# Expert weights in 2 MiB transfers instead of 1 MiB, with plain second-norm rows and two banks for the combine

## The chip, the cores and the metric

The kernel runs on one core of a Trainium2 chip. The metric is the device time of one execution in microseconds, the median of three runs. TensorE is PE in the rows (PEld is its weight load), VectorE is DVE, ScalarE is ACT, GpSimd is POOL, SyncE is SP; SPq is SP's sequencer, which issues the DMAs.

## The reference, cut to what matters

One layer of a streaming encoder over 384 tokens (256 prompt tokens and 8 x 16 decode tokens), width 1024: a combined projection, a pooling branch and a sparse-attention branch, an output projection, and then a mixture of experts, which is where the change lies:

```
h2 = rmsnorm(x, norm2_g)                                  # 384 x 1024
logits = h2 @ w_router + b_router                         # 32 experts, top 4, softmax gates
for each expert e, for the tokens that chose it:
    gu = h2 @ w_gate_up[e] + b_gate_up[e]                 # 1024 -> 2 x 1024
    g = min(gu[:, :1024], 7); u = clip(gu[:, 1024:], -7, 7)
    y = (g * sigmoid(1.702 g) * (u + 1)) @ w_down[e] + b_down[e]
    x[token] += gate * y
```

All in float32. Each expert has 8 MiB of w_gate_up and 4 MiB of w_down; the 32 experts have 384 MiB.

## The kernel before, in words

Each engine has its program written out, tied to the others by semaphores. The prologue (projection, attention, pooling, output projection) ends with the residual sum, the second norm (`second_norm`, L907), the transposes of h2 (L1342, L1346, L1353's inputs) and routing (L1353 to L1379), which yields for each expert the rank of its tokens.

The experts then go by in 16 turns of two experts, a = 0 and 1, which share TensorE's columns (64 token slots each). One turn of TensorE, `turn`:
- gate-up: eight contraction steps j. Step j takes one unit of each of the two experts and multiplies four blocks of 512 columns per expert into banks 0 to 3 (16 instructions, as a float32 matmul is two). 
- `combine`, behind step j = 1: six matmuls (12 instructions, L1416) spread the rows y of the turn before over the tokens; DVE adds each to x (`add_rows`, L990).
- `turn_back` (L1423) transposes gate and up; ACT and DVE make aT from them. Between these, `gather` (L1389), two halves of 24 instructions, collects the next turn's tokens: h2 is the stationary operand, the one-hot `pick` the moving one.
- down: two halves of four steps (L1471), behind a_ready, into banks 4 and 5; between the halves pickg is transposed (L1482).

The weights come as a stream of 1 MiB units (`STREAM`: 24 units a turn, 16 of gate-up and 8 of w_down; `LOADS` = 48 for two turns), 128 partitions x 2048 float32. In gate-up a partition p holds rows 8p to 8p + 7 of the matrix, and a unit is one of these rows: 8 KiB in one run in HBM. To match, h2 is written by `second_norm` with its columns permuted, so that slice c of 128 columns holds the columns 8p + c. A unit of w_down is two rows of each partition, 8 KiB in one run too.

SP issues the stream (`load`, L373) in order. There are `DEPTH` = 16 slots, ten in `near` and six in `ring`, the buffer of the prologue's weights, and for the first units only two `EXTRA` slots above. The first 18 units wait for the prologue: for mix_ready, for the ring's `released`, and the last two for h2_ready, since their place is also that of the norm's scratch. From unit 18 on SP waits for `unit_used`, which TensorE raises by 2 after each gate-up step, in the middle and at the end of each down half. The end of the stream is like its middle. After the last down projection TensorE combines once more (L1495), DVE adds, and SP writes x out (L402).

Of the kernel before, what the change touches and what calls it, by code (L numbers as in the profile page):

```python
# [14 lines left out]
P = 128  # L15
D = 1024
# [27 lines left out]
DEPTH = 16  # L44
EXTRA = 2
LOADS = 48
SCOL = 2048
# [9 lines left out]
STREAM = [(b, j, a) for b in range(2) for j in range(12) for a in range(2)]  # L57
GU_STEPS = 8
# [59 lines left out]
def build(nc, I, O):  # L118
    keep = ExitStack()
    with keep:  # L120
# [87 lines left out]
        near = at("near", 0, [P, 12, SCOL])  # L208
# [68 lines left out]
        g2_in, brow_in = sem("g2_in"), sem("brow_in")  # L277
        rank_moved, last_rows, x_done = sem("rank_moved"), sem("last_rows"), sem("x_done")
        slot_in = [sem(f"slot_in{q}") for q in range(DEPTH + EXTRA)]
# [19 lines left out]
        def place(k, first):  # L299

            return k if first and k < DEPTH + EXTRA else (k - EXTRA) % DEPTH

        def slot_of(k, first):

            q = place(k, first)
            if 10 <= q < DEPTH:
                return ring[:, q - 10, :]
            return near[:, q if q < 10 else q - 6, :]
# [18 lines left out]
        def _(sp):  # L327
# [33 lines left out]
            def source(k, group):  # L361

                b, j, a = STREAM[k]
                if j < GU_STEPS:
                    return bass.AP(gu_t, group * (4 * D * 2 * FF) + ((2 * b + a) * (D * 2 * FF) + j * 2 * FF),
                                   [[KC * 2 * FF, P], [1, SCOL]])
                h, m = divmod(j - GU_STEPS, 2)
                return bass.AP(dn_t, group * (4 * FF * D) + ((2 * b + a) * (FF * D) + h * (FF // 2) * D + 2 * m * D),
                               [[4 * D, P], [1, SCOL]])

# [6 lines left out]
            for k in range(DEPTH + EXTRA):  # L377
                if 10 <= k < DEPTH:
                    sp.wait_ge(released, PRO_UNITS - RING + (k - 10) + 1)
                if k == DEPTH:  # L380
                    sp.wait_ge(sumsq2, NT)
                    sp.wait_ge(h2_ready, NT)
                load(k, 0, True)
            sp.wait_ge(route_ready, 1)
            turns = turns_of(sp)
            for k in range(DEPTH + EXTRA, LOADS):
                sp.wait_ge(unit_used, k - DEPTH - 1 if k < 2 * DEPTH + EXTRA else k - DEPTH + 1)
                load(k, 0, True)
# [331 lines left out]
        def _(dve):  # L720
# [274 lines left out]
            def turn(it, lap, b, group, following, final):  # L995
# [10 lines left out]
                for q in range(6):  # L1006
                    add_rows(nth(6, q + 1), q // 2, q % 2, 4 + (q + 2) % 4, y_added)
# [44 lines left out]
        def _(pe):  # L1052
# [287 lines left out]
            for c in range(6):  # L1340
                for t in range(2):
                    T.transpose(bank[c][:, t * P:(t + 1) * P], h2[:, t, c * P:(c + 1) * P], ident)  # L1342
            pe.wait_ge(h2_ready, NT)
            for c in range(KC):
                for t in range(2 if c < 6 else 0, NT):
                    last = T.transpose(bank[c][:, t * P:(t + 1) * P], h2[:, t, c * P:(c + 1) * P], ident)  # L1346
                last.then_inc(h2_turned, 1)
# [49 lines left out]
            def turn(it, lap, b, first, final):  # L1397
# [5 lines left out]
                def unit_ready(k):  # L1403

                    q = place(k, first)
                    pe.wait_ge(slot_in[q], 16 if first and k < DEPTH + EXTRA else (it * 3 + (3 * lap + (k - EXTRA) // DEPTH + 1)) * 16)
# [20 lines left out]
                for j in range(GU_STEPS):  # L1427
                    if j == 0:
                        pe.wait_ge(xt_ready, nth(2, 1))
                    k = 24 * b + 2 * j  # L1430
                    for a in range(2):
                        unit_ready(k + a)
                    for n in range(4) if j < KC - 1 else (0, 2, 1, 3):
                        for a in range(2):
                            last = T.matmul(bank[n][64 * a:64 * a + 64, :], xT[:, j, 64 * a:64 * a + 64],  # L1435
                                            slot_of(k + a, first)[:, 512 * n:512 * n + 512], start=(j == 0), stop=(j == KC - 1))
                        if j == KC - 1:
                            last.then_inc(gu_done, 1)
                            if n == 1:
                                pe.wait_ge(gu_copied_a, nth(3, 1))  # L1440
                                turn_back(0)
# [19 lines left out]
                for h in range(2):  # L1461
                    pe.wait_ge(a_ready, nth(2, h + 1))
                    for c in range(4):
                        k = 24 * b + 16 + 4 * h + 2 * (c // 2)
                        if c % 2 == 0:
                            for a in range(2):
                                unit_ready(k + a)
                        for n in range(2):
                            for a in range(2):
                                o = D * (c % 2) + 512 * n  # L1470
                                last = T.matmul(bank[4 + n][64 * a:64 * a + 64, :], aT[:, 4 * h + c, 64 * a:64 * a + 64],  # L1471
                                                slot_of(k + a, first)[:, o:o + 512],
# [3 lines left out]
                        if c == 1:  # L1476
                            last.then_inc(unit_used, 2)
# [53 lines left out]
```

## Time and profile before

| | us |
|---|---|
| median of three runs | 1380.16 (1377.71 to 1383.67) |
| profiled execution, its own time | 1383.67 |
| its span, first to last instruction | 1381.9 |
| first expert matmul (L1435) | 444.08 |
| PE busy | 1279.9 |
| DMA packets of the SP queue | 69,440, 434.94 MB |

The span is the time between the first and the last instruction; the 1.8 us around it are start and end of the execution. The profile is of one execution, the slowest of the three runs. Of the span, 444 us lie ahead of the experts and 938 belong to them. A busy PE is not PE at its peak, and the sum of busy times says little about what bounds a stage; the rows below are chosen by stage.

### The profile page before, as it was taken

To read this page: it belongs to the slowest core of one execution; us is meant where nothing else is said; L and a number is where in the kernel's file an instruction comes from. 1 tells how busy PE (TensorE), PEld (TensorE's weight loads), DVE (VectorE), ACT (ScalarE), POOL (GpSimd) and SP (SyncE) were. 2 spreads that over 40 slices of the span, in tenths; PEclk is the share of its full clock that TensorE was granted. 3 is DMA by queue.
4 is the path that set the end of the run, shared out by engine and by line. 5 is a ranking of instruction groups with operands and counts; after the bars stand their busy time and mean duration, and the time that the engine had idled before them with its cause. 6 is when DMAs were issued, how large, how long until landed. Compare 5 with 4: busy or idle time off the path is not lost.

```text
span 1381.9 us, 14891 instructions
## 1 busy us (share of the span) xinstructions
PE 1279.9 (93%) x5759; PEld 603.7 (44%) x5759; DVE 329.3 (24%) x590; ACT 179.0 (13%) x361; POOL 34.0 (2%) x37
## 2 busy tenths in 40 slices
PE   5999996889888999999999999899999999999997
PEld 3435453765447434344343443434434343443433
DVE  1057004132131322123122221212312122221213
ACT  3121112130111001011010110101101010110101
POOL 4000004000000000000000000000000000000000
PEclk9999999889996999999999999999999999999999
DMA  9131231031663999999999999999999999999996
GB/s 319 61 122 62 95 122 61 1 130 61 272 248 119 385 392 420 420 420 420 421 421 421 421 421 421 421 421 421 421 420 422 421 421 421 421 421 420 420 421 282
DMA packets 73904, 443.28 MB, mean 321 GB/s; under 512 B 8163, under 2 KB 9963, under 8 KB 24206
## 3 DMA queue, kind: packets, MB, share of 16 engines
q1 hardware_dynamic: 69440, 434.94, 76.9%
q10 hardware_dynamic: 3198, 4.89, 1.0%
q0 software_dynamic: 1232, 2.97, 0.7%
q8 instruction: 24, 0.39, 0.1%
q14 instruction: 10, 0.08, 0.0%
HBM read 439.24 MB, written 3.53 MB: 320 GB/s over the span
## 4 chain that ended last, share of the span: by engine, by line
PE 55%; DMA 21%; SPq 4%; DVE 1%; issue 1%; ACT 1%; DVEq 0%; PEldq 0%; POOL 0%
PE bank L1435 17%; PE bank L1471 14%; DMA near<-in_w_gate_up 10%; DMA ring<-in_w_gate_up 8%; PE bank L1389 6%; SPq L373 4%; PE bank L1333 3%; PE bank L1273 3%; PE bank L1416 3%; PE bank L1423 3%; DMA ring<-in_w_down 2%; PE bank L1353 1%; DMA ring<-in_w_branch_pool 1%; PE bank L1285 1%; PE bank L1255 1%
## 5 line engine op out<-in xcount | busy, mean ns | idle before, releaser
L1435 PE MATMUL bank<-near,xT 128*64 128x512 f32 x1280 | 286.3, 595 | 19.0 <-DMA near<-in_w_gate_up 15.6
L1435 PE MATMUL bank<-ring,xT 128*64 128x512 f32 x768 | 172.3, 596 | 17.4 <-DMA ring<-in_w_gate_up 10.5
L1435 PEld LDWEIGHTS bank<-near,xT 128*64 128x64 f32 x1280 | 96.1, 137 | 199.5 <-issue 198.4
L1083 PE MATMUL bank<-ring,hT 128*128 128x512 f32 (+1 forms) x384 | 160.8, 579 | 1.2 <-DMA ring<-in_w_in 0.8
L990 DVE TENSOR_TENSOR x<-x,bank 128x512 f32<-128x512 f32 x102 | 70.2, 688 | 371.0 <-PE bank L1416 369.7
L1471 PE MATMUL bank<-near,aT 128*64 128x512 f32 x656 | 145.7, 595 | 1.8 <-DVE aT L1032 1.8
L1435 PEld LDWEIGHTS bank<-ring,xT 128*64 128x64 f32 x768 | 55.3, 137 | 126.7 <-issue 125.7
L1083 PEld LDWEIGHTS bank<-ring,hT 128*128 128x128 f32 x384 | 72.9, 191 | 85.1 <-issue 81.1
L690 ACT ACTIVATE gu<-bank 128x512 f32<-128x512 f32 x48 | 28.7, 597 | 555.0 <-PE bank L1435 555.0
L1389 PE MATMUL bank<-pick,h 128*128 128x128 f32 x768 | 93.2, 279 | 2.7 <-DVE pick L980 2.7
L1389 PEld LDWEIGHTS bank<-pick,h 128*128 128x128 f32 x768 | 90.8, 196 | 3.2 <-DVE pick L980 3.2
L1416 PE MATMUL bank<-y,back 128*128 128x512 f32 x192 | 86.7, 601 | 0.0
L1471 PEld LDWEIGHTS bank<-near,aT 128*64 128x64 f32 x656 | 45.5, 137 | 88.3 <-issue 85.3
L1471 PE MATMUL bank<-ring,aT 128*64 128x512 f32 x368 | 82.5, 596 | 1.6 <-DMA ring<-in_w_down 1.6
L1015 DVE COPY gu<-bank 128x512 f32<-128x512 f32 x16 | 11.1, 692 | 304.2 <-PE bank L1435 304.2
L1416 PEld LDWEIGHTS bank<-y,back 128*128 128x128 f32 x192 | 35.2, 190 | 51.3 <-issue 51.3
L1471 PEld LDWEIGHTS bank<-ring,aT 128*64 128x64 f32 x368 | 25.4, 137 | 47.8 <-issue 46.9
L1423 PEld LDWEIGHTS bank<-cst,gu 128*128 128x128 f32 x256 | 34.4, 209 | 26.0 <-issue 26.0
L1333 PE MATMUL bank<-ring,mixT 128*128 128x512 f32 x96 | 43.1, 612 | 2.5 <-DMA ring<-in_w_out 2.5
L1423 PE MATMUL bank<-cst,gu 128*128 128x128 f32 x256 | 41.7, 296 | 0.0
L701 ACT ACTIVATE y<-bank 128x512 f32<-128x512 f32 x31 | 18.5, 597 | 96.7 <-PE bank L1471 96.7
L1333 PEld LDWEIGHTS bank<-ring,mixT 128*128 128x128 f32 x96 | 18.8, 197 | 26.2 <-issue 26.2
(249 smaller groups left out, 794.0 us busy)
## 6 DMA issues: line engine op xcount, KB each, us to landing
near<-in_w_gate_up SPq DMA_DIRECT2D x160, 1024.0 KB, 26.4
ring<-in_w_gate_up SPq DMA_DIRECT2D x96, 1024.0 KB, 26.2
near<-in_w_down SPq DMA_DIRECT2D x82, 1024.0 KB, 26.5
ring<-in_w_down SPq DMA_DIRECT2D x46, 1024.0 KB, 26.2
ring<-in_w_in SPq DMA_DIRECT2D x16, 1024.0 KB, 8.0
ring<-in_w_out SPq DMA_DIRECT2D x4, 1024.0 KB, 5.9
ring<-in_cache_k SPq DMA_DIRECT2D x2, 1024.0 KB, 6.7
ring<-in_cache_v SPq DMA_DIRECT2D x2, 1024.0 KB, 6.7
```

The costliest lines, as they stand in the source:

```text
L373: sp.dma_start(slot_of(k, first), source(k, group)).then_inc(slot_in[place(k, first)], 16)
L690: A.activation(gu[:, 512 * q:512 * q + 512], bank[q][:, :], ACT.Copy).then_inc(gu_copied_a, 1)
L701: A.activation(y[:, 512 * q:512 * q + 512], bank[4 + q][:, :], ACT.Copy).then_inc(rows_ready, 1)
L990: V.tensor_tensor(x[:, t, 512 * h:512 * h + 512], x[:, t, 512 * h:512 * h + 512], bank[b][:, :], ALU.add).then_inc(done, 1)
L1083: last = T.matmul(bank[3 * (m % 2) + t][:, 0:w], hT[:, c, t * P:(t + 1) * P], ring[:, u % RING, (c % 4) * w:(c % 4 + 1) * w], start=(c == ...
L1273: return T.matmul(bank[b][:, :], src[:, c, t * P:(t + 1) * P], ring[:, (u0 + c // 2) % RING, o:o + 512], start=(c == 0), stop=(c == 3))
L1333: last = T.matmul(bank[6 + m % 2][:, :], mixT[:, c, t * P:(t + 1) * P], ring[:, (wo_u + c // 2) % RING, o:o + 512], start=(c == 0), stop=( ...
L1389: last = T.matmul(bank[6 + half][:, c * P:(c + 1) * P], h2[:, t, (4 * half + c) * P:(4 * half + c + 1) * P], pick[:, t, :, :].rearrange("p ...
L1416: T.matmul(bank[4 + (q + 2) % 4][:, :], back[:, t, :], y[:, 512 * h:512 * h + 512], start=True, stop=True).then_inc(y_part, 1)
L1423: last = T.transpose(bank[q][:, c * P:(c + 1) * P], gu[:, c0:c0 + 509:4], ident)
L1435: last = T.matmul(bank[n][64 * a:64 * a + 64, :], xT[:, j, 64 * a:64 * a + 64], slot_of(k + a, first)[:, 512 * n:512 * n + 512], start=(j ...
L1471: last = T.matmul(bank[4 + n][64 * a:64 * a + 64, :], aT[:, 4 * h + c, 64 * a:64 * a + 64], slot_of(k + a, first)[:, o:o + 512], start=(h ...
```

## The change

- The unit becomes 2 MiB: 128 partitions x 4096 float32, 16 KiB in one run. `SCOL` is 4096, `DEPTH` 8, `LOADS` 24, `GU_STEPS` 4; near has six slots of 16 KiB, ring holds three, and the one extra slot is near[5]. Bytes in SBUF are the same.
- A gate-up step waits for two 2 MiB units, does the two rows r of each (32 instructions), and releases both behind them. `combine` stands behind step 0, which is the same place in the arithmetic. A down half waits for its whole pair and releases it at its end.
- The last pair of w_down is issued as four pieces of 1 MiB, with semaphores `last_in`, and the last down half waits for them in two steps.
- `second_norm` writes h2 in plain order, and the transposes and the gathers read it with a step of eight elements (`h2[:, t, c::KC]`).
- `combine` uses banks 6 and 7 in place of 4 to 7, so that from the third matmul on each waits for the add two before it.

```diff
-DEPTH = 16
-EXTRA = 2
-LOADS = 48
-SCOL = 2048
+DEPTH = 8
+LOADS = 24
+SCOL = 2 * 2048
...
-STREAM = [(b, j, a) for b in range(2) for j in range(12) for a in range(2)]
-GU_STEPS = 8
+STREAM = [(b, j, a) for b in range(2) for j in range(6) for a in range(2)]
+GU_STEPS = 4
...
-        near = at("near", 0, [P, 12, SCOL])
+        near = at("near", 0, [P, 6, SCOL])
...
+        last_in = [sem(f"last_in{q}") for q in range(4)]
...
-            return k if first and k < DEPTH + EXTRA else (k - EXTRA) % DEPTH
+            return k if first and k <= DEPTH else (k - 1) % DEPTH
...
-            if 10 <= q < DEPTH:
-                return ring[:, q - 10, :]
-            return near[:, q if q < 10 else q - 6, :]
+            if q in (5, 6, 7):
+                return ring[:, 2 * (q - 5):2 * (q - 5) + 2, :].rearrange("p a n -> p (a n)")
+            return near[:, min(q, 5), :]
...
-                    return bass.AP(gu_t, group * (4 * D * 2 * FF) + ((2 * b + a) * (D * 2 * FF) + j * 2 * FF),
+                    return bass.AP(gu_t, group * (4 * D * 2 * FF) + ((2 * b + a) * (D * 2 * FF) + 2 * j * 2 * FF),
                                    [[KC * 2 * FF, P], [1, SCOL]])
-                h, m = divmod(j - GU_STEPS, 2)
-                return bass.AP(dn_t, group * (4 * FF * D) + ((2 * b + a) * (FF * D) + h * (FF // 2) * D + 2 * m * D),
-                               [[4 * D, P], [1, SCOL]])
+                return bass.AP(dn_t, group * (4 * FF * D) + ((2 * b + a) * (FF * D) + (j - GU_STEPS) * (FF // 2) * D + row * D),
+                               [[4 * D, P], [1, rows * D]])
...
-            for k in range(DEPTH + EXTRA):
-                if 10 <= k < DEPTH:
-                    sp.wait_ge(released, PRO_UNITS - RING + (k - 10) + 1)
-                if k == DEPTH:
+            for k in range(DEPTH + 1):
+                if 5 <= k < 8:
+                    sp.wait_ge(released, PRO_UNITS - RING + 2 * (k - 5) + 2)
+                if k == 8:
                     sp.wait_ge(sumsq2, NT)
                     sp.wait_ge(h2_ready, NT)
                 load(k, 0, True)
...
-            for k in range(DEPTH + EXTRA, LOADS):
-                sp.wait_ge(unit_used, k - DEPTH - 1 if k < 2 * DEPTH + EXTRA else k - DEPTH + 1)
+            for k in range(DEPTH + 1, LOADS):
+                sp.wait_ge(unit_used, k - DEPTH if k <= 2 * DEPTH else k - DEPTH + 1)
...
-            for k in range(LOADS):
+            for k in range(LOADS - 2):
                 sp.wait_ge(unit_used, turns * LOADS + (LOADS + k - DEPTH + 1))
                 load(k, PAIRS_E // 2 - 1, False)
+            sp.wait_ge(unit_used, turns * LOADS + (2 * LOADS - DEPTH))
+            for piece in range(2):
+                for a in range(2):
+                    k = LOADS - 2 + a
+                    sp.dma_start(slot_of(k, False)[:, piece * 2 * D:(piece + 1) * 2 * D],
+                                 source(k, PAIRS_E // 2 - 1, 2, 2 * piece)).then_inc(last_in[2 * piece + a], 16)
...
-                V.scalar_tensor_tensor(h2[:, t, :].rearrange("p (c q) -> p q c", c=KC), x[:, t, :].rearrange("p (q c) -> p q c", c=KC),
-                                       rsx[:, t:t + 1], g2row[:, :].rearrange("p (q c) -> p q c", c=KC), ALU.mult, ALU.mult).then_inc(h2_ready, 1)
+                V.scalar_tensor_tensor(h2[:, t, :], x[:, t, :], rsx[:, t:t + 1], g2row[:], ALU.mult, ALU.mult).then_inc(h2_ready, 1)
...
-                    add_rows(nth(6, q + 1), q // 2, q % 2, 4 + (q + 2) % 4, y_added)
+                    add_rows(nth(6, q + 1), q // 2, q % 2, 6 + q % 2, y_added)
...
-                        last = T.matmul(bank[6 + half][:, c * P:(c + 1) * P], h2[:, t, (4 * half + c) * P:(4 * half + c + 1) * P],
+                        last = T.matmul(bank[6 + half][:, c * P:(c + 1) * P], h2[:, t, 4 * half + c::KC],
...
-                        if q >= 4:
-                            pe.wait_ge(y_added, nth(6, q - 3))
-                        T.matmul(bank[4 + (q + 2) % 4][:, :], back[:, t, :], y[:, 512 * h:512 * h + 512],
+                        if q >= 2:
+                            pe.wait_ge(y_added, nth(6, q - 1))
+                        T.matmul(bank[6 + q % 2][:, :], back[:, t, :], y[:, 512 * h:512 * h + 512],
...
-                    for n in range(4) if j < KC - 1 else (0, 2, 1, 3):
-                        for a in range(2):
-                            last = T.matmul(bank[n][64 * a:64 * a + 64, :], xT[:, j, 64 * a:64 * a + 64],
-                                            slot_of(k + a, first)[:, 512 * n:512 * n + 512], start=(j == 0), stop=(j == KC - 1))
+                    for r in range(2):
+                        w = 2 * j + r
+                        for n in range(4) if w < KC - 1 else (0, 2, 1, 3):
+                            for a in range(2):
+                                last = T.matmul(bank[n][64 * a:64 * a + 64, :], xT[:, w, 64 * a:64 * a + 64],
+                                                slot_of(k + a, first)[:, 2 * FF * r + 512 * n:2 * FF * r + 512 * n + 512],
+                                                start=(w == 0), stop=(w == KC - 1))
...
-                    if j < KC - 1:
+                    if j < GU_STEPS - 1:
                         last.then_inc(unit_used, 2)
-                    if j == 1:
+                    if j == 0:
                         combine()
...
+                    k = 12 * b + 8 + 2 * h
+                    split = final and h == 1
+                    if not split:
+                        for a in range(2):
+                            unit_ready(k + a)
                     for c in range(4):
-                        k = 24 * b + 16 + 4 * h + 2 * (c // 2)
-                        if c % 2 == 0:
+                        if split and c % 2 == 0:
                             for a in range(2):
-                                unit_ready(k + a)
+                                pe.wait_ge(last_in[c + a], 16)
...
-                        if c == 1:
-                            last.then_inc(unit_used, 2)
```

## Rows read from the trace of the kernel before

**Rows 1.** The page: span, GB/s by slice, queues: packets, MB, share.

```profile
span 1381.9 us, 14891 instructions
...
GB/s 319 61 122 62 95 122 61 1 130 61 272 248 119 385 392 420 420 420 420 421 421 421 421 421 421 421 421 421 421 420 422 421 421 421 421 421 420 420 421 282
...
q1 hardware_dynamic: 69440, 434.94, 76.9%
...
q8 instruction: 24, 0.39, 0.1%
```

**Rows 2.** Windows by stage: busy us of each engine, clock, DMA share, GB/s.

```profile
1020.00:1140.00 120.00, 112.82 (x547) 48.05 (x544) 26.35 (x44) 11.83 (x22) 0.00 (x0) 1.00 1.01 421
```

**Rows 3.** The chain that ended last, in order: start, us, what.

```profile
500.12 7.09 PE bank L1435 x32
...
781.39 7.09 PE bank L1435 x32
...
870.60 2.80 PE bank L1435 x12
...
875.76 2.68 PE bank L1389 x24
...
990.18 2.79 PE bank L1435 x12
```

**Rows 4.** Waits of PE, 840 to 1300 us: total, times, longest.

```profile
PE bank L1435 <- DMA near<-in_w_gate_up: 12.4, 12, 1.3
...
PE bank L1435 <- PE bank L1471: 3.1, 5, 1.0
```

**Rows 5.** Timeline of PE, last turn: start, us, instruction, [idle before].

```profile
1348.89 2.79 PE L1435 MATMUL bank<-near,xT 128*64 128x512 f32 x12 [1.33 <-DMA near<-in_w_gate_up]
...
1356.85 7.09 PE L1471 MATMUL bank<-near,aT 128*64 128x512 f32 x32 [1.82 <-DVE aT L1032]
...
1369.69 3.65 PE L1471 MATMUL bank<-ring,aT 128*64 128x512 f32 x16 [1.25 <-DMA ring<-in_w_down]
```

**Rows 6.** Windows at the experts' start: us, clock, DMA share, GB/s.

```profile
448.00:450.00 2.00, 1.00 0.66 156
458.00:462.00 4.00, 1.00 0.58 186
490.00:494.00 4.00, 1.00 0.62 227
```

**Rows 7.** Timeline of SP's sequencer, first issues after routing.

```profile
447.78 13.17 SPq L373 DMA_DIRECT2D near<-in_w_down  x6
...
492.15 8.63 SPq L373 DMA_DIRECT2D near<-in_w_gate_up  x6
```

**Rows 8.** DVE groups by form: busy us, mean ns, idle before.

```profile
L907 DVE SCALAR_TENSOR_TENSOR h<-x,small,g2row 128x1024 f32<-128x1024 f32 x3 | 6.0, 1988 | 0.1
...
L797 DVE TENSOR_TENSOR square<-zqk 128x1024 f32<-128x1024 f32 x3 | 3.7, 1225 | 13.2 <-ACT zqk L504 13.1
```

**Rows 9.** Timeline of PE: stepped transposes, and half a gather.

```profile
357.07 2.96 PE L1322 MATMUL bank<-cst,mixed 128*128 128x128 f32 x24 [2.24 <-DVE mixed L901]
...
478.61 2.84 PE L1389 MATMUL bank<-pick,h 128*128 128x128 f32 x24
```

**Rows 10.** Window while w_in loads: us, clock, DMA share, GB/s.

```profile
18.00:30.00 12.00, 0.86 1.05 388
```

**Rows 11.** Timeline of one combine and its first add.

```profile
904.64 5.42 PE L1416 MATMUL bank<-y,back 128*128 128x512 f32 x12
...
905.81 0.69 DVE L990 TENSOR_TENSOR x<-x,bank 128x512 f32<-128x512 f32 x1 [22.99 <-PE bank L1416]
```

**Rows 12.** Timeline of PE: transposes of h2, the router's matmuls.

```profile
410.15 2.67 PE L1346 MATMUL bank<-cst,h 128*128 128x128 f32 x12 [2.84 <-DVE h L907]
...
413.52 10.42 PE L1353 MATMUL bank<-wr,h2T 128*128 128x32 f32 x48 [0.70 <-issue]
```

**Rows 13.** Window of the router's matmuls: busy us, clock, DMA.

```profile
413.50:424.00 10.50, 10.48 (x49) 10.44 (x50) 0.02 (x1) 0.00 (x0) 0.00 (x0) 0.50 0.97 391
```

More of the change, by code:

```diff
@@ L277, in build @@
         g2_in, brow_in = sem("g2_in"), sem("brow_in")
+        last_in = [sem(f"last_in{q}") for q in range(4)]
         rank_moved, last_rows, x_done = sem("rank_moved"), sem("last_rows"), sem("x_done")
-        slot_in = [sem(f"slot_in{q}") for q in range(DEPTH + EXTRA)]
+        slot_in = [sem(f"slot_in{q}") for q in range(DEPTH + 1)]
         unit_used = sem("unit_used")
@@ L359, in _, with source @@
             gu_t, dn_t = I["w_gate_up"].tensor, I["w_down"].tensor
-            def source(k, group):
+            def source(k, group, rows=4, row=0):
                 b, j, a = STREAM[k]
                 if j < GU_STEPS:
-                    return bass.AP(gu_t, group * (4 * D * 2 * FF) + ((2 * b + a) * (D * 2 * FF) + j * 2 * FF),
+                    return bass.AP(gu_t, group * (4 * D * 2 * FF) + ((2 * b + a) * (D * 2 * FF) + 2 * j * 2 * FF),
                                    [[KC * 2 * FF, P], [1, SCOL]])
-                h, m = divmod(j - GU_STEPS, 2)
-                return bass.AP(dn_t, group * (4 * FF * D) + ((2 * b + a) * (FF * D) + h * (FF // 2) * D + 2 * m * D),
-                               [[4 * D, P], [1, SCOL]])
+                return bass.AP(dn_t, group * (4 * FF * D) + ((2 * b + a) * (FF * D) + (j - GU_STEPS) * (FF // 2) * D + row * D),
+                               [[4 * D, P], [1, rows * D]])
             def load(k, group, first):
@@ L1341, in _ @@
                 for t in range(2):
-                    T.transpose(bank[c][:, t * P:(t + 1) * P], h2[:, t, c * P:(c + 1) * P], ident)
+                    T.transpose(bank[c][:, t * P:(t + 1) * P], h2[:, t, c::KC], ident)
             pe.wait_ge(h2_ready, NT)
@@ L1345, in _ @@
                 for t in range(2 if c < 6 else 0, NT):
-                    last = T.transpose(bank[c][:, t * P:(t + 1) * P], h2[:, t, c * P:(c + 1) * P], ident)
+                    last = T.transpose(bank[c][:, t * P:(t + 1) * P], h2[:, t, c::KC], ident)
                 last.then_inc(h2_turned, 1)
@@ L1405, in unit_ready @@
                     q = place(k, first)
-                    pe.wait_ge(slot_in[q], 16 if first and k < DEPTH + EXTRA else (it * 3 + (3 * lap + (k - EXTRA) // DEPTH + 1)) * 16)
+                    pe.wait_ge(slot_in[q], 16 if first and k <= DEPTH else (it * 3 + (3 * lap + (k - 1) // DEPTH + 1)) * 16)
                 def combine():
@@ L1429, in turn @@
                         pe.wait_ge(xt_ready, nth(2, 1))
-                    k = 24 * b + 2 * j
+                    k = 12 * b + 2 * j
                     for a in range(2):
                         unit_ready(k + a)
-                    for n in range(4) if j < KC - 1 else (0, 2, 1, 3):
-                        for a in range(2):
-                            last = T.matmul(bank[n][64 * a:64 * a + 64, :], xT[:, j, 64 * a:64 * a + 64],
-                                            slot_of(k + a, first)[:, 512 * n:512 * n + 512], start=(j == 0), stop=(j == KC - 1))
[L1437 to L1441, printed above, removed]
-                    if j < KC - 1:
+                    for r in range(2):
[5 more added lines that the diff above has]
+                                                start=(w == 0), stop=(w == KC - 1))
+                            if w == KC - 1:
+                                last.then_inc(gu_done, 1)
+                                if n == 1:
+                                    pe.wait_ge(gu_copied_a, nth(3, 1))
+                                    turn_back(0)
+                    if j < GU_STEPS - 1:
                         last.then_inc(unit_used, 2)
-                    if j == 1:
+                    if j == 0:
                         combine()
@@ L1462, in turn @@
                     pe.wait_ge(a_ready, nth(2, h + 1))
+                    k = 12 * b + 8 + 2 * h
[3 more added lines that the diff above has]
+                            unit_ready(k + a)
                     for c in range(4):
-                        k = 24 * b + 16 + 4 * h + 2 * (c // 2)
-                        if c % 2 == 0:
+                        if split and c % 2 == 0:
                             for a in range(2):
-                                unit_ready(k + a)
+                                pe.wait_ge(last_in[c + a], 16)
                         for n in range(2):
                             for a in range(2):
-                                o = D * (c % 2) + 512 * n
                                 last = T.matmul(bank[4 + n][64 * a:64 * a + 64, :], aT[:, 4 * h + c, 64 * a:64 * a + 64],
-                                                slot_of(k + a, first)[:, o:o + 512],
+                                                slot_of(k + a, first)[:, D * c + 512 * n:D * c + 512 * n + 512],
                                                 start=(h == 0 and c == 0), stop=(h == 1 and c == 3))
```

## The prediction

> **What bounds the kernel now.** I read the page first. It gives the span and, in the row of slices, GB/s: from slice 15 on nearly every slice stands at 420 to 422 [rows 1]. That is the expert part: 384 MiB of weights. The windows by stage say the same for one long stretch: 421 GB/s at a DMA share of 1.01, with PE idle for 7 of 120 us [rows 2]. The chain that ended last says since when. Up to about 840 us it is PE's own work from turn to turn, five turns in 281.27 us, so 56.25 us a turn; from 870 on each turn's chain passes through a weight transfer, and two turns lie 119.58 us apart, 59.79 each [rows 3]. 59.79 us is 24 MiB at 421 GB/s. Where PE waits in that part it is for weights or, for less, for its own semaphores [rows 4]. So the stream never pauses after the first turns, and the end is: when the stream starts, what it idles in the first turns, how fast it runs, and what PE has left when the last bytes land. PE's own lead does not count: PE alone would finish the last down projection at 444.1 + 15 x 56.25 + 50.9 (a turn less two gathers, 5.36) = 1338.7, while it ends at 1369.69 + 3.65 = 1373.3 [rows 3, 5]. Every PE term below is therefore free up to a point that I work out, and every stream term counts in full.
>
> **Start of the stream.** The first 18 MiB are loaded before routing is done, in both kernels, behind the same waits (released, h2_ready). Then SP needs unit_used. Before, the first release follows one contraction step, 16 instructions in 3.54 us; SP issues at 447.78 and bytes flow from about 448.8 [rows 6, 7]. After, the first release follows a 2 MiB pair, 32 instructions in 7.09 us [rows 3]: 3.54 us later. **+3.5 us.**
>
> The first gather and routing stand ahead of this. second_norm writes h2 in plain order. Its permuted form takes 1.99 us; the nearest plain row with two SBUF inputs of 128x1024 takes 1.225 [rows 8]. Two of the three are covered by the residual matmuls, the third is what PE waits for: **-0.8 us**. The bounds are nothing (if it is the scalar operand that costs) and -0.8; the plain row is of the same engine and size, so I take it. The transposes and gathers now read h2 as stationary operand with a step of eight elements. The trace has such a read: 24 transposes of mixed in 2.96 us, against 24 contiguous gather instructions in 2.84 [rows 9]. That is 0.12 per half gather: **+0.2 us** for the first one.
>
> **Idle of the stream in the first turns.** I walk the releases. A pair of 1 MiB units lasts 4.98 us. Before: releases at 447.7 and 451.2 last until 458.8, the next comes at 460.1, behind combine's 5.4 us [rows 11], and flows at 461.2; the window 458 to 462 shows a share of 0.58 [rows 6]. Six more pairs last until 491; the release after them frees only the one-time slots, so the next issue is at 492.15, and 490 to 494 shows 0.62 [rows 6, 7]. My walk gives 4.4 us of idle. After: 4 MiB released at 451.2 last until 462; the next release is at 464, behind combine and two rows: 3.1 us idle. Three pairs reach 494.4, the one unit freed at 492.1 reaches 499.3, the next is freed at 499.7: 1.9 idle. The second turn's second release misses by 0.8. From there 4 MiB per release is enough: the longest stretch without one is 14 us (gathers and first down half), and 12 MiB, 29 us, are in the queue. 5.8 against 4.4: **+1.4 us**.
>
> **Rate.** This is the disputed term. The loads of w_in move 2 KiB runs (512 float32) and in a full stretch run at 388 GB/s [rows 10]; the expert loads move 8 KiB runs at 421 [rows 2]. Per engine, 64 KiB then take 2.703 and 2.491 us; the 24 packets more cost 212 ns, 8.8 ns each. The packet count agrees with one packet per run and one per engine at the end of each DMA: 384 expert loads make 49,152 + 6,144 of the 69,440 [rows 1]. With 16 KiB runs, two MiB save eight packets and one completion per engine: 70 to 79 ns of 4,982. There are 183 such units after the first: -12.9 to -14.5. **-13.7 us.** The bounds are nothing, if a 16 KiB run is still moved as two packets or the cost lies elsewhere, and -14.5. The instruction queue moved 24 packets of 16 KiB (0.39 MB) [rows 1], so such packets exist; I stay with the saving. From 421 the rate would go to 427 GB/s.
>
> The Trainium skill, DMA: Bandwidth & Descriptors, Why small descriptors are slow, puts the fixed cost of a packet at about 3 cycles, which I turn into an estimate of 3.5 ns and 5 us in place of 13.7. The two rates above give 8.8 ns, and I go by them.
>
> **Tail.** Let T be the moment when the last unit lands. Before, the last contraction step starts at 1348.89, the down projection 7.96 us later at 1356.85, its last quarter at T = 1369.69, and PE is done at T + 3.65 [rows 5]. After, the last gate-up pair is a 2 MiB pair followed by four units of 4.91: its two rows start at T - 19.6, the second of them 3.54 later, the down projection at T - 8.1, its second half (7.09 + 0.45 of pickg transposes) at T - 0.6, and it ends 7.2 later at T + 6.6. The split of the last pair in two pieces serves no more, as PE is late by itself. **+2.9 us.** Combining and writing out are the same.
>
> **On PE, covered.** Combine had four banks, now two: from the third matmul on each waits for the add two before it. A matmul (two instructions) comes every 0.88 us, (5.42 - 0.59) / 11 x 2; the first add ends at 905.81 + 0.69 = 906.50, while the third matmul would start at 904.64 + 1.76 = 906.40 [rows 11]. With the way of a semaphore that is about 0.2 us at each reuse of a bank, twice, and a little for a weight load that is no longer ahead: 0.5 us a turn, between 0.4 and 4 (four waits at 1.0, the longest wait for PE's own semaphores in rows 4). Behind it stand the next gate-up rows, whose data has landed. The gathers add 0.25. PE's turn becomes 57.0 against the stream's 58.9. PE alone would then finish at 1338.7 + 15 x 0.75 = 1350, the stream at 1366.9: covered, until the additions reach 1.87 us a turn.
>
> **Sum.** 3.5 - 0.8 + 0.2 + 1.4 - 13.7 + 2.9 = -6.5 us. The profiled execution took 1383.67 (span 1381.9, 1.8 outside it) and is the slowest of the three runs; its sum is 1377.2. Against the median, 1380.16, it gives 1373.7, and I predict **1374 us**. 0.5%, about what can be told from no change here, is 6.9 us: the forecast lies beside that line, 1373.3.
>
> **Rivals.**
> *The rate does not rise* (packets stay at 8 KiB, or time goes by bytes). For it: no expert row has a longer run. Then the coarse units only cost: 3.5 - 0.8 + 0.2 + 0.3 (less idle, as the stream is slower) + 2.9 = +6.1, 1386. This is also the case in which the change does not do what it says. 27%.
> *A packet costs less than the fit*, because the 2 KiB stretch is slow for another reason as well. With 3.5 ns for each, the saving is 5.2 and the time 1382. Of its own 8%; the skill's 3 cycles are this case.
> *PE becomes the bound.* Place: combine and the gathers. At 3 us a turn PE finishes at 1338.7 + 45 = 1383.7 in the profile, 10.4 later than now: 1391. It decides from 1.87 us, and is slower by over 0.5% from 2.8. For it: a waiting PE also loses its ahead-loaded weights. Against it: adds of 0.69 us beside matmuls of 0.88, and the strided row. 10%. The Trainium skill, SBUF — State Buffer, Door 1, says that reads which change their 16-byte line at each element pay a penalty; a step of eight float32 does. If that doubled the gathers, a turn would take 5.4 us more and the end come 50 us later; the rows of the stepped read [rows 9] show 0.12 us in 2.84.
> *The clock stays up in routing.* PE stood still for 2.84 us before the transposes that wait for the last h2, and in the stretch behind them the granted clock was 0.50, its lower level of 1.2 GHz; the router's matmuls took 10.42 us at it [rows 12, 13]. With h2 0.8 us earlier PE idles less, and at 2.4 GHz they would take about half: -5, 1369. The other way, a pair's wait in one piece (1.9 us a turn) could let the clock fall; at the end that would make 7.3 us of the last quarter's 3.65, +3.7 at most. 10% for the gain; the loss is inside the forecast's range.
>
> **How the numbers follow.** The forecast has 45%; its own range is 1370 to 1378. Half of it is faster by over 0.5%, half is within. With the clock's 10%, faster is 0.33. The missing rate has its middle at 1386 and the line at 1387: 14 of 27 within, 13 beyond. PE as bound is 10 slower. Slower: 0.23; within: 0.44. The range leaves out a tenth on either side: 1368 to 1388.
>
> **What would show it.** Rate: the SP queue's packets, 42,080 if runs go as one packet, 66,400 if they are cut; 427 GB/s in the windows. Start: SP's first issue after routing at about 451. Idle: gaps at 462, 499 and 521. Tail: the last down half without a wait on DMA, and PE ending over 6 us after the last landing. PE: combine at 5.9 instead of 5.42, the half gather at 2.96, L907's successor at 1.23. The prediction is wrong if the rate stays at 421, if PE's chain holds the end without DMA in it, or if the stream shows gaps behind 600 us.

## The result, and the profile after

The changed kernel takes **1447.89 us** in the median of four runs (1445.21 to 1450.32), the kernel before 1379.63 (1377.71 to 1383.67): a ratio of 1.049, 95% interval 1.046 to 1.0521. It is 68 us slower, where 6 us faster was forecast, and lies outside the range. The profiled execution has a span of 1446.2 us against 1381.9.

The page of the changed kernel: the span, GB/s in 40 slices, the SP queue, and the engines' shares of the chain that ended last.

```profile
span 1446.2 us, 14163 instructions
...
GB/s 304 88 88 59 149 116 0 61 99 111 334 185 160 363 391 372 424 389 401 410 382 431 386 425 381 384 424 387 423 389 426 380 386 429 381 426 389 417 387 123
...
q1 hardware_dynamic: 42080, 434.93, 72.7%
...
PE 79%; DVE 2%; DMA 1%; ACT 1%; issue 1%; DVEq 0%; SPq 0%; POOL 0%; PEldq 0%
```

Against [rows 1] the level of 420 has gone: the slices swing between 380 and 430. The packets are exactly the 42,080 forecast for runs that go as one packet of 16 KiB. DMA has 1% of the chain of the whole execution and TensorE 79%; from 870 to 1020 us the chain holds nothing but TensorE's own work, apart from pauses of up to 0.95 us ahead of a turn. The window in the middle of the experts, and PE's waits from 840 to 1300 us:

```profile
1020.00:1140.00 120.00, 118.62 (x532) 56.61 (x530) 23.47 (x40) 11.82 (x22) 0.00 (x0) 1.00 0.95 400
```

```profile
PE bank L1441 <- PE bank L1481: 4.5, 7, 1.0
```

PE is idle for 1.4 of 120 us in place of 7 [rows 2], the DMA share is 0.95, and there is no wait for weights at all; before, there were [rows 4]. The chain, three turn starts and what lies between:

```profile
882.62 7.09 PE bank L1441 x32
889.71 5.73 PE bank L1420 x12
...
917.69 5.70 PE bank L1393 x24
...
924.35 5.71 PE bank L1393 x24
...
945.53 7.09 PE bank L1441 x32
...
1007.89 7.09 PE bank L1441 x32
```

A turn takes 945.53 - 882.62 = 62.91 us (the next one 62.36, as the pause ahead of it is 0.38 us and not 0.95), against 56.25 of PE's own work and 59.79 with the stream as bound [rows 3]. Combine (L1420) has 5.73 us. Each half gather (L1393) has 5.70 in place of 2.68: 6.04 us more a turn. The weight loads, grouped by form (busy us, mean ns of one), say which part of it:

```profile
L1393 PEld LDWEIGHTS bank<-pick,h 128*128 128x128 f32 x768 | 185.2, 334 | 3.2 <-DVE pick L984 3.2
...
L1490 PEld LDWEIGHTS bank<-cst,pickg 128*128 128x128 f32 x48 | 5.0, 140 | 13.0 <-issue 13.0
...
L1326 PEld LDWEIGHTS bank<-cst,mixed 128*128 128x128 f32 x24 | 2.8, 193 | 3.1 <-DVE mixed L906 3.1
...
L1346 PEld LDWEIGHTS bank<-cst,h 128*128 128x128 f32 x12 | 1.4, 193 | 0.9 <-issue 0.9
```

The same groups in the kernel before (gather, pickg's transposes, mixed's transposes, the first transposes of h2), not shown so far:

```profile
L1389 PEld LDWEIGHTS bank<-pick,h 128*128 128x128 f32 x768 | 90.8, 196 | 3.2 <-DVE pick L980 3.2
...
L1482 PEld LDWEIGHTS bank<-cst,pickg 128*128 128x128 f32 x48 | 4.9, 140 | 13.0 <-issue 13.0
...
L1322 PEld LDWEIGHTS bank<-cst,mixed 128*128 128x128 f32 x24 | 2.8, 194 | 3.1 <-DVE mixed L901 3.1
...
L1342 PEld LDWEIGHTS bank<-cst,h 128*128 128x128 f32 x12 | 1.3, 140 | 0.9 <-issue 0.9
```

A weight load of the gather went from 196 to 334 ns. Those of the h2 transposes, which read slices of the same form, went from 140 to 193.

The first gather of all stands ahead of the experts, as one group of 48 instructions. Timeline of PE, before and then after:

```profile
436.23 7.92 PE L1389 MATMUL bank<-pick,h 128*128 128x128 f32 x48 [2.68 <-DVE pick L980]
```

```profile
433.01 11.74 PE L1393 MATMUL bank<-pick,h 128*128 128x128 f32 x48 [2.68 <-DVE pick L984]
```

It takes 3.82 us more, and the experts can't begin without it. That they begin only 0.6 us later is due to the prologue, which in this execution was 3.35 us ahead when the router's matmuls began (410.17, before 413.52 [rows 12]).

The other steps: SP's first issues after routing (timeline), the second norm (DVE group), and PE's last down half.

```profile
451.81 13.14 SPq L372 DMA_DIRECT2D near<-in_w_down  x3
...
499.23 8.39 SPq L372 DMA_DIRECT2D near<-in_w_gate_up  x3
```

```profile
L912 DVE SCALAR_TENSOR_TENSOR h<-x,small,g2row 128x1024 f32<-128x1024 f32 x3 | 3.9, 1284 | 0.1
```

```profile
1430.56 7.09 PE L1481 MATMUL bank<-ring,aT 128*64 128x512 f32 x32
```

The first issue comes 7.12 us behind the first expert matmul at 444.69, the norm takes 1.284 us, and the last down half waits for nothing. The last down projection ends 64.2 us later than before (1430.56 + 7.02 against 1369.69 + 3.65), and all but 0.6 of this arises behind the first expert matmul (444.69 against 444.08). The two profiled executions, 1448.01 and 1383.67 us, are 64.3 apart and not 68, as that of the kernel before was its slowest.

### The profile page after: what moved, and what is told of

It reads as the page before. It is cut to its first block, busy times and chain, and to the rows that moved or that the text cites. A ratio compares the mean times of both kernels' runs of the same rounds, so it can differ in the third digit from the quotient of the medians.

```text
span 1446.2 us, 14163 instructions
## 1 busy us (share of the span) xinstructions
PE 1374.1 (95%) x5759; PEld 687.7 (48%) x5759; DVE 327.3 (23%) x590; ACT 178.9 (12%) x361; POOL 34.0 (2%) x37
## 3 DMA queue, kind: packets, MB, share of 16 engines
q1 hardware_dynamic: 42080, 434.93, 72.7%
## 4 chain that ended last, share of the span: by engine, by line
PE 79%; DVE 2%; DMA 1%; ACT 1%; issue 1%; DVEq 0%; SPq 0%; POOL 0%; PEldq 0%
PE bank L1441 31%; PE bank L1481 16%; PE bank L1393 13%; PE bank L1420 6%; PE bank L1337 3%; PE bank L1277 3%; PE bank L1427 2%; PE bank L1357 1%; DMA wpool<-in_w_pool 1%; PE bank L1490 1%; PE bank L1289 1%; PE bank L1259 0%; PE bank L1258 0%; DMA ring<-in_w_out 0%; ACT logit L600 0%
## 5 line engine op out<-in xcount | busy, mean ns | idle before, releaser
L1441 PE MATMUL bank<-near,xT 128*64 128x512 f32 x1280 | 337.9, 594 | 3.3 <-PE bank L1481 3.3
L1441 PE MATMUL bank<-ring,xT 128*64 128x512 f32 x768 | 226.0, 595 | 6.4 <-PE bank L1481 6.4
L1393 PE MATMUL bank<-pick,h 128*128 128x128 f32 x768 | 187.7, 403 | 2.7 <-DVE pick L984 2.7
L1393 PEld LDWEIGHTS bank<-pick,h 128*128 128x128 f32 x768 | 185.2, 334 | 3.2 <-DVE pick L984 3.2
L1441 PEld LDWEIGHTS bank<-near,xT 128*64 128x64 f32 x1280 | 109.2, 137 | 150.5 <-issue 149.4
L1481 PE MATMUL bank<-near,aT 128*64 128x512 f32 x656 | 171.7, 601 | 1.8 <-DVE aT L1036 1.8
L1441 PEld LDWEIGHTS bank<-ring,xT 128*64 128x64 f32 x768 | 69.8, 137 | 147.6 <-issue 146.6
L1481 PE MATMUL bank<-ring,aT 128*64 128x512 f32 x368 | 106.3, 595 | 0.0
L1420 PE MATMUL bank<-y,back 128*128 128x512 f32 x192 | 92.8, 618 | 0.0
L1420 PEld LDWEIGHTS bank<-y,back 128*128 128x128 f32 x192 | 30.0, 188 | 62.6 <-DVE x L994 41.9
L681 ACT ACTIVATE xT<-bank 128x512 f32<-128x512 f32 x32 | 19.1, 597 | 156.3 <-PE bank L1393 156.3
L1023 DVE TENSOR_TENSOR tg<-bank,bguT 128x512 f32<-128x512 f32 x32 | 22.1, 692 | 66.6 <-PE bank L1427 66.6
```

Source lines behind the costliest of these rows:

```text
L681: A.activation(xT[:, 4 * half:4 * half + 4, :], bank[6 + half][:, :].rearrange("p (c s) -> p c s", c=4), ACT.Copy).then_inc(xt_ready, 1)
L1023: chain(V.tensor_tensor(g.rearrange("p c (a s) -> p c a s", a=2), bank[h][:, :].rearrange("p (c a s) -> p c a s", c=4, a=2), bc(bguT, pair ...
L1420: T.matmul(bank[6 + q % 2][:, :], back[:, t, :], y[:, 512 * h:512 * h + 512], start=True, stop=True).then_inc(y_part, 1)
L1441: last = T.matmul(bank[n][64 * a:64 * a + 64, :], xT[:, w, 64 * a:64 * a + 64], slot_of(k + a, first)[:, 2 * FF * r + 512 * n:2 * FF * r + ...
```

## The experiments

The profiles of one and the same kernel differ in when the experts begin, by up to 5 us (see the end). So beside the medians I give the expert part: from the first expert matmul to the end of the last down projection. It was 1373.34 - 444.08 = 929.3 us before. (A last half of 32 instructions is counted with 7.02 us, from its start to that of the next group; the 7.09 and 3.65 of the rows run 0.07 further.)

### Undoing the stepped reads: e1_plain_reads

```diff
 # of the changed kernel
-                V.scalar_tensor_tensor(h2[:, t, :], x[:, t, :], rsx[:, t:t + 1], g2row[:], ALU.mult, ALU.mult)
+                V.scalar_tensor_tensor(h2[:, t, :].rearrange("p (c q) -> p q c", c=KC), x[:, t, :].rearrange("p (q c) -> p q c", c=KC),
+                                       rsx[:, t:t + 1], g2row[:, :].rearrange("p (q c) -> p q c", c=KC), ALU.mult, ALU.mult)
...
-  h2[:, t, c::KC] (transposes), h2[:, t, 4 * half + c::KC] (gathers)
+  h2[:, t, c * P:(c + 1) * P],  h2[:, t, (4 * half + c) * P:(4 * half + c + 1) * P]
```

> The changed kernel with the second norm and the reads of h2 as before (h2 written permuted, transposes and gathers read it contiguously); 2 MiB units and two banks stay. Theory 1 (the gathers with a stepped stationary operand made TensorE the bound: 5.70 us a half in place of 2.68, 6.04 us a turn): a turn's own work falls from 62.9 to 56.9 us, the stream at 427 GB/s becomes the bound again with 58.9 us a turn, and the time is the forecast without the plain norm, 1373 to 1377 us. Theory 2 (the coarse units starve TensorE or the stream, and the stepped read only fills the gaps): the time stays above 1420 us, and the trace shows PE waiting on weights.

Measured: 1374.26 us, ratio 0.9944 (0.9924 to 0.9963). The window, and the timeline of PE's first expert matmuls and last down half:

```profile
1020.00:1140.00 120.00, 116.32 (x564) 48.40 (x562) 26.31 (x44) 11.83 (x22) 0.00 (x0) 1.00 1.01 428
```

```profile
443.74 7.09 PE L1442 MATMUL bank<-near,xT 128*64 128x512 f32 x32
```

```profile
1358.10 7.09 PE L1482 MATMUL bank<-ring,aT 128*64 128x512 f32 x32
```

The stream runs at 428 GB/s without a break and is the bound again. The expert part is 1365.1 - 443.7 = 921.4 us. Theory 1 holds: with plain reads the coarse units gain more than they cost.

### The stepped reads alone: e2_stepped_only

```diff
 # of the kernel before: the same lines, the other way
```

> The kernel before with only the plain second norm and the stepped reads of h2. Theory 1: half a gather takes 5.7 us, a turn 62.3, and the last down projection ends at about 447 + 15 x 62.3 + 50.9 = 1432 in place of 1373, so the time is 1438 to 1444 us. Theory 2: 1380 to 1390 us.

Measured: 1442.20 us, ratio 1.0446 (1.0428 to 1.0463). The chain:

```profile
945.29 7.09 PE bank L1434 x32
952.38 5.35 PE bank L1415 x12
...
979.99 5.69 PE bank L1388 x24
...
1007.25 7.09 PE bank L1434 x32
```

A turn is 1007.25 - 945.29 = 61.96 us. With units of 1 MiB and four banks the plain norm and the stepped reads alone make the kernel 61 us slower than the kernel before measured beside it (1381.17).

### The 2 MiB units alone: e3_units_only

```diff
 # of e1
-  bank[6 + q % 2], waits from q >= 2
+  bank[4 + (q + 2) % 4], waits from q >= 4
```

> The kernel before with only the 2 MiB units (plain reads of h2, four banks in combine). Theory 1: combine's two banks cost 0.38 us a turn, all covered by the stream, so this is equal to e1 within 2 us: 1372 to 1377. If combine's waits do reach the end, it is 6 us faster than e1 (16 x 0.38). If 16 KiB runs gave no rate, it would be 1386.

Measured: 1371.80 us, ratio 0.9942 (0.9925 to 0.9959). PE's first expert matmuls and last down half:

```profile
440.11 7.09 PE L1442 MATMUL bank<-near,xT 128*64 128x512 f32 x32
```

```profile
1354.22 7.09 PE L1482 MATMUL bank<-ring,aT 128*64 128x512 f32 x32
```

The expert part is 1361.2 - 440.1 = 921.1 us, that of e1 within 0.3. Combine's two banks cost nothing at the end, as long as the stream is the bound. The medians of e1 and e3 are 2.5 us apart, but in the two profiles the experts begin 3.6 us apart (443.74 and 440.11), ahead of all that the two kernels do differently.

### Is it the matmul or the gather: e4_plain_matmul

```diff
 # of the changed kernel; the product with the identity is the transpose still
-  T.transpose(bank[c][:, t * P:(t + 1) * P], h2[:, t, c::KC], ident)
+  T.matmul(bank[c][:, t * P:(t + 1) * P], h2[:, t, c::KC], ident, start=True, stop=True)
```

> The changed kernel, with the 24 transposes of h2 issued as ordinary matmuls against the identity instead of as transposes; same stationary slices with a step of eight. If an ordinary float32 matmul pays for the step and a transpose does not, their weight loads take 335 ns in place of 193 at full clock, and 12 of them about 2.85 us in place of 1.5. If it is something of the gather alone (its moving operand, its banks), they stay at 193 ns. The time moves by 3 us at most in either case.

The weight loads of these lines (busy us, mean ns):

```profile
L1350 PEld LDWEIGHTS bank<-cst,h 128*128 128x128 f32 x24 | 5.8, 335 | 0.0
L1346 PEld LDWEIGHTS bank<-cst,h 128*128 128x128 f32 x24 | 5.8, 334 | 0.9 <-issue 0.9
```

334 ns where the transposes had 193, on the same operand. Twelve operations are now 24 instructions, as a float32 matmul is two and a transpose one. The time was 1450.24 us in one run. So the step makes the weight load of an ordinary float32 matmul dearer than that of a transpose, and this does not take the gather's moving operand or banks.

### How large a step: e9_step2 and e10_step4

```diff
 # of the kernel before; slice c starts at (c // STEP) * STEP * P + c % STEP
+                for ch in range(KC // STEP):     # h2 written in groups of STEP columns
...
-  h2[:, t, c * P:(c + 1) * P]
+  h2[:, t, cols(c)]                              # 128 columns, STEP apart; STEP = 2, 4
```

> The kernel before with h2 laid out so that transposes and gathers read it with a step of two float32 (8 bytes), written by four DVE instructions a tile. Theory A (what costs is that each element lies in another 16-byte line; with step two a line still gives two elements): the gather's weight loads stay at 192 ns, half a gather at 2.7 us, the time at 1380 to 1384. Theory B (the cost grows with the step, 192 ns at one and 335 at eight): loads of 210 to 250 ns, half a gather 3.0 to 4 us; the time is 1380 to 1395, as TensorE has 3.5 us a turn to spare.

> The same with a step of four float32 (16 bytes), written by two DVE instructions. Theory A: one element a line, as with step eight, so loads of 335 ns, half a gather 5.7 us, and 1438 to 1446. Theory B: loads of 240 to 290 ns, half a gather 3.7 to 4.7 us, 1385 to 1415.

Measured, one run each: 1381.68 and 1439.34 us, before 1379.50 beside them. The gather's weight loads, step two and then step four:

```profile
L1402 PEld LDWEIGHTS bank<-pick,h 128*128 128x128 f32 x768 | 95.8, 201 | 3.2 <-DVE pick L993 3.2
```

```profile
L1402 PEld LDWEIGHTS bank<-pick,h 128*128 128x128 f32 x768 | 181.6, 328 | 3.2 <-DVE pick L993 3.2
```

The mean is 196 ns at step one, 201 at two, 328 at four, 334 at eight. It is a cliff between 8 and 16 bytes, not a slope: theory A. The Trainium skill, SBUF — State Buffer, Door 1, has it so: lines of 16 bytes, of which at least two accesses must fall into one for the full rate. These four numbers agree with that; they do not agree with the stride that the same section calls free for float32, four elements, at which a load took 328 ns. (e5_step2 and e6_step4, the same two layouts written by one DVE instruction a tile, gave no result.)

The cliff is the matmul's and not the transposes'. The first h2 transposes, in e9 and then in e10:

```profile
L1355 PEld LDWEIGHTS bank<-cst,h 128*128 128x128 f32 x12 | 1.5, 208 | 0.9 <-issue 0.9
```

```profile
L1355 PEld LDWEIGHTS bank<-cst,h 128*128 128x128 f32 x12 | 1.5, 209 | 0.9 <-issue 0.9
```

Their weight loads take 140 ns at step one, 208 at two, 209 at four and 193 at eight. A step of two costs them as much as any other, though a line then still gives two elements. So the line of 16 bytes accounts for the gather's loads and not for these; what sets the price of a stepped transpose stays open.

### The tail: e7_fine_tail, and again e12_fine_tail_again

```diff
 # of e3: the last three pairs, not only the last, in pieces of 1 MiB with semaphores of their own
-            for k in range(LOADS - 2):
+            for k in range(LOADS - 6):
...
+            for m in range(3):
+                sp.wait_ge(unit_used, turns * LOADS + (2 * LOADS - DEPTH - 4 + 2 * m))
+                for piece in range(2):
+                    for a in range(2):
+                        half_load(LOADS - 6 + 2 * m + a, PAIRS_E // 2 - 1, False, piece, last_in[4 * m + 2 * piece + a])
```

> The kernel of e3 (2 MiB units, plain reads, four banks) with the last three pairs of units issued and awaited as 1 MiB pieces. If the coarse last pairs cost 2.9 us at the end as forecast, this takes that back less 0.25 for the shorter runs: the last quarter of the down projection waits on its piece again, and the time is 2.6 us under e3, ratio to before 0.992. If the tail was covered by something else, it is equal to e3.

> The kernel of e7 again, beside e11 on the same chip, so that the two can be compared: 1369 to 1370, 919.4 us from the first expert matmul to the end of the last down projection.

Measured: 1369.57 us, ratio 0.9921 (0.9903 to 0.9939), and 1371.56, ratio 0.9926 (0.9901 to 0.9952). PE in e7, first expert matmuls and last quarter, and in e12, first expert matmuls and last half:

```profile
438.92 7.09 PE L1452 MATMUL bank<-near,xT 128*64 128x512 f32 x32
```

```profile
1354.62 3.65 PE L1492 MATMUL bank<-ring,aT 128*64 128x512 f32 x16 [0.49 <-DMA ring<-in_w_down]
```

```profile
443.64 7.09 PE L1452 MATMUL bank<-near,xT 128*64 128x512 f32 x32
```

```profile
1356.58 7.09 PE L1492 MATMUL bank<-ring,aT 128*64 128x512 f32 x32
```

In e7 the last quarter waits for its piece again, and the expert part is 1358.3 - 438.9 = 919.4 us, 1.7 under e3. The second time, with the first expert matmul 7.1 us ahead of the first issue at 450.76, it is 1363.6 - 443.6 = 920.0, and the last half does not wait. So the pieces take back 1.1 to 1.7 us where 2.6 were expected, and the same kernel differs by 0.6 between two profiles. What they remove can be seen in e3, where the last pair of gate-up units is waited for as a whole; in e7 and e12 PE does not stand still there:

```profile
1335.34 6.23 PE L1442 MATMUL bank<-near,xT 128*64 128x512 f32 x28 [2.59 <-DMA near<-in_w_gate_up]
```

The intervals of e3, e7 and e12 overlap; by the medians alone nothing could be said of the tail.

### The start: e8_fine_ends and e11_fine_start

```diff
 # of e7: units 9 to 19 (e11: to 23) in two pieces, the first behind a semaphore raised half-way
+                        last.then_inc(half_used, 1)     # behind row r = 0, or c == 1 of a down half
...
+                        half_load(k, 0, True, piece, early_in[k - 9] if piece == 0 else slot_in[place(k, True)])
```

> e7 and also, in the first turn, releases and loads by halves of a unit (eleven units in two pieces). If the late first release costs 3.5 us and the coarse releases 1.4 us of idle stream as forecast, this is 4 to 5 us under e7, some 1364, ratio to before 0.988 to 0.990; SP's first issue after routing comes 3.54 us behind the first expert matmul. If the stream's start does not set the end, it is equal to e7.

> e8 with the half releases and half loads carried on to the units that the second turn's first two steps free (fifteen units in two pieces). e8's first issue came 3.4 us earlier behind the first expert matmul than e7's, but its stream stood still again at 518 to 522 us (share 0.63), where e7's did not. Theory 1 (a gap in which the stream waits for a release starts it anew, so that time gained ahead of it is lost): with that gap gone the stream ends 2 to 3 us earlier, counted from the first expert matmul, and the time is 1366 to 1368. Theory 2 (the shorter runs eat what the start gives): as e8, 918 us from the first expert matmul to the end of the last down projection.

Measured: e8 1371.98 us, ratio 0.9921 (0.9905 to 0.9938); e11 1367.12 (1364.99 to 1371.55), ratio 0.9914 (0.9891 to 0.9936). SP's first issues, the first expert matmul and the last quarter in e8, and the window 518 to 522 us (clock, DMA share, GB/s) of e8 and then e11:

```profile
448.13 12.69 SPq L366 DMA_DIRECT2D near<-in_w_down  x5
```

```profile
444.43 7.09 PE L1465 MATMUL bank<-near,xT 128*64 128x512 f32 x32
```

```profile
1358.94 3.65 PE L1507 MATMUL bank<-ring,aT 128*64 128x512 f32 x16 [0.52 <-DMA ring<-in_w_down]
```

```profile
518.00:522.00 4.00, 1.00 0.63 193
```

```profile
518.00:522.00 4.00, 1.00 1.01 422
```

The first issue did move from 7.1 to 3.7 us behind the first expert matmul, and yet e8 has an expert part of 918.2 us, only 1.2 under e7, where 4 to 5 us were expected. In e11 the gap at 520 is closed and the part is 917.6 (1349.69 + 7.02 less 439.12, the rows of PE below), 2.4 under e12 beside it. Theory 1 wanted 2 to 3 us from closing that gap; the expert part gained 0.6, no more than two profiles of one kernel differ by, so this step is theory 2's as far as can be told. That e11's time lies in theory 1's range of 1366 to 1368 is luck: in the profiles its experts began 5.3 us earlier than e8's (439.12 and 444.43).

```profile
439.12 7.09 PE L1462 MATMUL bank<-near,xT 128*64 128x512 f32 x32
```

```profile
1349.69 7.09 PE L1504 MATMUL bank<-ring,aT 128*64 128x512 f32 x32
```

The windows show where a part of it went. Time is counted from the first expert matmul. In the first 90 us e11's stream is ahead of e8's (376 against 364 GB/s, worth 2.6 us), but in the next 20 us it falls back, e8 and then e11:

```profile
534.43:554.43 20.00, 1.00 1.00 422
```

```profile
529.12:549.12 20.00, 1.00 0.95 395
```

Half of the gain, 1.3 us (20 x 27 / 422), is lost again in a gap that opens later. The rest is within what rounding, the four further units in pieces and the spread between profiles can make, and is not resolved.

e11 has the lowest median of the study, 0.9914 of the kernel before with its interval below 1. Its interval overlaps those of e1, e3, e7, e8 and e12, so the order among these is not shown.

## Why the prediction was wrong, point by point

**What bounds the kernel.** The stream before, with PE 3.5 us a turn behind it: e1 and e3 bear it out.

**The stepped read: the step that failed.** The prediction put it at 0.12 us per half gather, "on PE, covered", and at +0.2 us for the first gather. It is 3.02 per half (5.70 less 2.68), 6.04 us a turn and not 0.25, and 3.82 for the first gather. So PE's turn became 62.4 to 62.9 us and not 57.0, longer than the stream's 58.9, and the wait for weights from which the whole forecast was counted was gone. The price came from setting 24 stepped transposes of mixed beside 24 contiguous instructions of a gather [rows 9] and finding them equal. They are different operations: a transpose's weight load is 140 ns contiguous and 194 at this step, a float32 matmul's 196 and 334. A cheap operation with the penalty looked like a dear one without. Like with like stood in the same trace, 140 against 194 ns: 54 ns on each of 48 loads would have been 2.6 us a turn, with combine's 0.5 more than the 1.87 from which PE decides. That would have been too little still (e4 shows why: an ordinary matmul loses 138 ns), but it would have made the forecast a slower kernel.

**The rival, and the threshold.** "PE becomes the bound" is what happened, and it had 10%. Its formula held, given the turn that was measured: 1338.7 + 15 x (62.91 - 56.25) = 1438.6 for the end of the last down projection, measured 1430.56 + 7.02 = 1437.6. The doubling of the gathers, which the prediction worked out beside the Trainium skill's rule on 16-byte lines, 5.4 us a turn and 50 at the end, came near: 6.04 a turn were measured, of which it falls 11% short, and 64.2 at the end, of which it falls 22% short, since fifteen turns add up the missing 0.64 us and combine's 0.38 comes on top. It was set aside for the row of the transposes.

**Start of the stream.** First issue 7.12 us behind the first expert matmul, against 3.70 before [rows 7]: 3.42 later where 3.54 was forecast. **The plain norm.** 1.284 us for 1.988, so -0.7 for -0.8; PE's wait for the last h2 went from 2.84 [rows 12] to 2.08 us. In the time it is outweighed by the first gather.

**Idle.** Start and idle together were to cost 4.9 us. In the window 444 to 526 us of e1 the stream moved 29.2 MB at an average of 356 GB/s, before 30.3 at 369; at 428 and 421 GB/s that leaves 13.8 and 10.1 us without flow, 3.7 more. Over the first 90 us from each run's own first expert matmul (361 and 374 GB/s) it is 4.0. The two windows, before and then e1:

```profile
444.00:526.00 82.00, 1.00 0.91 369
526.00:1300.00 774.00, 1.00 1.01 421
```

```profile
444.00:526.00 82.00, 1.00 0.87 356
526.00:1300.00 774.00, 1.00 1.01 428
```

**Rate.** Forecast 427 GB/s, measured 428 from 526 to 1300 us in e1, and one packet per 16 KiB run. That is 14.9 us over 366 MiB for the 13.7 of the sum, where rounding to whole GB/s alone leaves 1 us either way at each rate. It is what 8.8 ns a packet, from 388 and 421 GB/s, led one to expect. The longer runs came together with fewer and larger transfers, and no run separates the two, so that it is the packets that cost is argued and not shown.

**Tail.** Mis-sized: 2.9 in the sum; e7 and e12 took back 1.1 to 1.7, and with the 0.25 that their own shorter runs cost by the sum it is 1.4 to 2.0.

**Combine.** 5.73 for 5.35 in the chain, 0.38 a turn where 0.5 was put; covered in e1 and e3. In the changed kernel, with PE as the bound, it counts in full, 6 us in 16 turns. Two turns with the same pause of 0.38 us ahead of the next one, 61.96 us in e2 and 62.36 in the changed kernel (1007.89 - 945.53), differ by 0.40.

Without the stepped read the expert part changed by -7.9 us (e1), where the same terms of the sum (3.5, 1.4, -13.7, 2.9) give -5.9; the gain of the rate was larger and the costs of start and tail were smaller. Put together as measured, 4.0 for start and idle, -14.9 for the rate and 1.4 to 2.0 for the tail give -8.9 to -9.5, past the -7.9 by about what the rounding of the rates allows. The clock stayed as it was in the router's stretch, whose matmuls took 10.42 us again although PE's wait ahead of it had become shorter, so that rival did not come into it.

## What to carry to other kernels

Take the price of an operand's access pattern only from a row of the same operation: a transpose and a float32 matmul differ in what they cost before any step is added, and one's penalty can hide in the other's base. When a sum says "covered until x us a turn", look for the terms whose price is least certain and ask which of them could reach x; here 48 instructions a turn needed only 39 ns each. And store a stationary operand so that neighbouring columns lie together: permuted writes of 2 us each in three tiles spared 94 us of weight loading (185.2 less 90.8), which was 61 us of the kernel's time (e2).

## What the runs showed of the hardware that was not expected

- Float32 stationary operands of 128 columns with a step of 1, 2, 4 and 8 elements: 196, 201, 328 and 334 ns a weight load in a matmul. In a transpose: 140, 208, 209 and 193.
- The pace follows less than the load: 24 instructions of a half gather went from 2.68 to 5.70 us, 112 to 237 ns each, while the load alone grew by 138.
- The start of the experts moves from one execution to the next: 438.92 us in e7, 443.64 us in e12, which is the same kernel. These 4.7 us are most of the 5.4 us between the two executions (1368.61 and 1374.02), and more than any of the ends that were refined here. 3.0 of them are there at the first h2 transposes (402.26 and 405.29 us). Another part comes behind these, where the granted clock from 425 to 440 us was 0.67 in e7 and 0.50 in e12.
- The clock in the router's stretch moves too: its 48 matmuls took 10.42 us in the kernel before, the changed kernel and eight runs of this study, and 7.40 and 7.44 us in e9 and e11 (granted 0.68 from 412.5 to 422 us in e9).
